# A gated recurrence laid out in four phases per head: tanh in place of sigmoid, state chains split by direction

**Profile.** One profiled execution on the slowest core, in us unless ns is written; L12 is line 12 of the kernel. 1 busy time (PEld: TensorE's weight loads), 2 busy tenths in 40 slices (PEclk: granted clock), 3 DMA queues, 4 the chain that ended last, 5 costly groups with the idle time before them and its releaser, 6 DMA issues.

```text
span 2901.1 us, 49580 instructions; the slowest of 8 cores (2827.5 to 2901.1 us)
## 1 busy us (share of the span) xinstructions
PE 1942.1 (67%) x17376; PEld 1410.4 (49%) x17376; DVE 1280.0 (44%) x3168; ACT 1034.7 (36%) x2132; POOL 1000.2 (34%) x1155
## 2 busy tenths in 40 slices
PE   7977746764564675776666656478389999999000
PEld 7974323443443333533444434333177887888000
DVE  0013546355445554255734444554433433433656
ACT  0025445555653233555645455223111111111222
POOL 0000634143333143064413432214334444443454
PEclk9999888876785787888878767567678887888555
DMA  5556775732120455666743320224354655352898
GB/s 151 152 141 187 122 132 130 103 59 44 23 48 2 165 168 153 197 124 149 148 66 63 59 52 1 80 88 167 136 230 172 222 199 187 132 198 72 265 331 308
DMA packets 109444, 393.73 MB, mean 136 GB/s; under 512 B 25485, under 2 KB 38029, under 8 KB 98064
## 3 DMA queue, kind: packets, MB, share of 16 engines
q0 software_dynamic: 44208, 188.10, 26.7%
q1 hardware_dynamic: 64992, 202.47, 22.1%
HBM read 575.19 MB, written 147.52 MB: 249 GB/s over the span
## 4 chain that ended last, share of the span: by engine, by line
PE 50%; DMA 14%; DVE 13%; ACT 11%; issue 7%; POOL 5%; SPq 1%; DVEq 0%; POOLq 0%; ACTq 0%
PE ps L400 6%; PE ps L1654 6%; PE ps L1669 5%; PE ps L1660 5%; PE ps L869 5%; PE ps L1319 5%; DMA yf<-y_pairs 4%; DMA bias<-biasg 4%; DVE Bx L964 3%; PE ps L1334 2%; POOL dm L988 2%; PE ps L880 2%; PE ps L591 2%; PE ps L602 2%; DMA wx<-wexp_bf,widx 2%
## 5 line engine op out<-in xcount | busy, mean ns | idle before, releaser
L1680 ACT ACTIVATE sa<-ps 128x512 f32<-128x512 f32 x81 | 48.4, 597 | 461.4 <-PE ps L1654 461.4
L869 PE MATMUL ps<-hT,hgw 128*128 128x512 bf16 x768 | 200.5, 414 | 4.3 <-ACT mixT L733 1.9
L988 POOL TENSOR_TENSOR dm<-Bx 128x512 f32<-128x512 f32 x64 | 73.9, 1155 | 367.1 <-DVE Bx L964 367.1
L1654 PEld LDWEIGHTS ps<-hTb,wx 128*128 128x128 bf16 x2592 | 179.9, 109 | 35.0 <-issue 34.8
L1654 PE MATMUL ps<-hTb,wx 128*128 128x128 bf16 x2592 | 187.5, 241 | 9.1 <-DMA wx<-wexp_bf,widx 7.1
L1660 PE MATMUL ps<-hTb,wx 128*128 128x128 bf16 x2592 | 183.6, 238 | 0.0
L1669 PE MATMUL ps<-wx,uT 128*128 128x512 bf16 x648 | 183.4, 435 | 0.0
L705 ACT ACTIVATE Pt<-S 128x384 bf16<-128x384 f32 (+1 forms) x256 | 138.6, 581 | 116.6 <-DVE S L816 115.6
L1716 DVE TENSOR_TENSOR uT<-sa,ps 128x256 bf16<-128x256 f32 x162 | 68.1, 421 | 251.7 <-PE ps L1660 243.9
L400 PE MATMUL ps<-scT,wst 128*128 128x3 f32 x768 | 164.0, 353 | 18.5 <-DMA wst<-w_mod 18.5
L591 PE MATMUL ps<-hT,wqk 128*128 128x512 bf16 x512 | 147.7, 427 | 41.5 <-DVE rec L829 34.0
(11 more groups left out here) (254 smaller groups left out, 4137.1 us busy)
## 6 DMA issues: line engine op xcount, KB each, us to landing
wexp_bf<-w_exp POOLq DMA_DIRECT2D x16, 3072.0 KB, 25.6
yf<-y_pairs SPq DMA_DIRECT2D x32, 1024.0 KB, 13.6
wst<-w_mod SPq DMA_DIRECT2D x12, 2048.0 KB, 10.6
bias<-biasg SPq DMA_DIRECT2D x16, 1152.0 KB, 11.0
xst<-x SPq DMA_DIRECT2D x32, 512.0 KB, 5.0
xin<-x SPq DMA_DIRECT2D x32, 512.0 KB, 5.5
x_mixed<-x SPq DMA_DIRECT2D x32, 512.0 KB, 3.3
xf<-x_mixed SPq DMA_DIRECT2D x32, 512.0 KB, 10.5
```

Source lines behind the costliest of these rows:

```text
L869: o = pe.e.matmul(pb, w[:, k, :], hT[:, k, t512(i)], start=k == 0, stop=k == 7)
L1654: o = pe.e.matmul(bank(t % 2)[:, fc * 128:(fc + 1) * 128], w[:, k * 512 + fc * 128:k * 512 + (fc + 1) * 128], h[:, k, :], start=k == 0, st ...
```

**Timings so far.**

- median of three runs: 2890.0 us (2875.64 to 2913.41)
- the profiled execution: 2902.67 us, span of its slowest core 2901.1 us
- busy share of the span: PE, DVE, ACT, POOL: 67%, 44%, 36%, 34%
- recurrence of the first sequence, core 0: from 537.5 to 940 us
- recurrence of the second sequence, core 0: from 1456.5 to 1866.5 us

**Reference program.**

```
f  = lb + (1 - lb) * sigmoid(f_pre)          # per direction; k = 1 - f, logf = log(f)
q  = silu(hg_q);  v = hg_i;  gate = silu(hg_g)
per chunk:  b = cumsum(logf)
            o = (q*exp(b)) @ S + causal(q*exp(b) , k*exp(-b)) @ v
            S = exp(b_end) * S + (k*exp(b_end - b))^T @ v
out = rms(o_forward + flip(o_backward)) * gain * silu(g)
```

**Patch.** The order of the recurrence is new, and with it some formulas.

- Sigmoid is gone: f, b and c are kept as `th` = tanh(-x/2), and the constants are changed to suit (k is (th + 1) * exp(..) with the factor (1 - lb)/2 moved into the Exp as a bias `lnh`; Ln reads `nhalf * th + omh`). The two constants and `lnh` are computed once at the start of the kernel.
- A head has four phases of four slots. Slots 0 to 3: projections f, q, c (and the backward chain of the head before). Slots 4 to 7: forward decays, with the projections v and w. Slots 8 to 11: projections b and g, with this head's own forward chain. Slots 12 to 15: backward decays, no projections.
- In a phase of decays the blocks overlap: Ln of two blocks first, then Exp of one beside Ln of a later one.
- The state chain of one direction stands alone, 16 steps at a time, in bank 3 only; the forward results are kept in `Tf` (two buffers), the backward ones in `Tr`. DVE makes 15 steps instead of 16.
- The output goes from the last quarter to the first: scores in slots 2, 3, 8, 9, sums in 4, 5, 10, 12. The squares of a quarter are one ACT instruction into `hsqb` and one DVE sum (`o_sum`), not four with a running sum.
- Projections rotate over three banks, `At` has four buffers. Exp for q is written over `dm`.
- The weight reloads (`RELOAD`) and the cast of one expert's weights move to slots 6 to 13.

```diff
-        PROJ = [("q", i) for i in range(4)] + [("g", i) for i in range(4)] + [("f", i) for i in range(4)] + [("c", 0)] + [("b", i) for i in range(4)] + [("v", i) for i in range(4)] + [("w", 0)]
-        PER_SLOT = [2, 2, 2, 2, 2, 1, 2, 1, 1, 1, 1, 1, 1, 1, 1, 1]
+        PROJ = [("f", 0), ("q", 0), ("f", 1), ("q", 1), ("f", 2), ("q", 2), ("f", 3), ("q", 3), ("c", 0),
+                ("v", 0), ("v", 1), ("w", 0), ("v", 2), ("v", 3),
+                ("b", 0), ("b", 1), ("b", 2), ("b", 3), ("g", 0), ("g", 1), ("g", 2), ("g", 3)]
+        PER_SLOT = [3, 2, 2, 2, 1, 2, 1, 1, 2, 2, 2, 2, 0, 0, 0, 0]
...
-                o = act.e.activation(sn[dr][:, t512(i)], pb, AF.Sigmoid, scale=-1.0)
+                o = act.e.activation(th[dr][:, t512(i)], pb, AF.Tanh, scale=-0.5)
...
+        def gate_phase_act(act, b, g, dr, k):
+
+            if k == 0:
+                gate_ln(act, b, g, dr, 0)
+                gate_ln(act, b, g, dr, 1)
+                ctx_ln(act, b, g, dr)
+            elif k < 3:
+                gate_exp(act, b, g, dr, k - 1)
+                gate_ln(act, b, g, dr, k + 1)
+                if k == 1:
+                    ctx_exp(act, b, g, dr)
+            else:
+                gate_exp(act, b, g, dr, 2)
+                gate_exp(act, b, g, dr, 3)
+                gin_exp(act, b, g, dr)
...
+        def gate_phase_dve(dve, b, g, dr, k):
+            if k == 0:
+                gate_scan(dve, b, g, dr, 0)
+                gate_scan(dve, b, g, dr, 1)
+                ctx_scan(dve, b, g, dr)
+            elif k < 3:
+                gate_mul(dve, b, g, dr, k - 1)
+                gate_scan(dve, b, g, dr, k + 1)
...
+            claim(pe, [3], (DVE, ("ws", b, h, dr, min(4 * qi + 3, 14))))
...
+                        if s in (6, 11):
+                            o_sum(dve, b, h, 3 if s == 6 else 1)
+                        if s == 7:
+                            o_norm(dve, b, h, 3)
+                            o_sum(dve, b, h, 2)
```

More of the change, by code:

```diff
@@ L389, in p0_act @@
             act.e.activation(scT[:], scT[:], AF.Silu).then_inc(*done(ACT, "scT"))
+            act.wait_ge(*when(DVE, "oml"))
+            act.e.activation(lnh[:], oml[:], AF.Ln, scale=0.5).then_inc(*done(ACT, "lnh"))
             V.here(ACT, "end", "p0")
@@ L1121, in hg_act, with o_turn @@
+        def o_turn(pe, b, h, qq):
+            pe.wait_ge(*when(DVE, "ohn", b, h, qq))
+            claim(pe, [7], (ACT, ("mixh", b, h, qq)))
+            for c in range(4):
+                o = pe.e.transpose(bank(7).bitcast(BF16)[:, c * 128:(c + 1) * 128], ohn[qq % 2][:, c, :], ident16[:])
+            o.then_inc(*done(PE, "oturn", b, h, qq))
         def hg_act(act, b):
@@ new lines, in o_sum, with o_norm @@
+        def o_sum(dve, b, h, qq):
+            dve.wait_ge(*when(ACT, "hsq", b, h, qq))
+            p = out_before(h, qq, 2)
+            if p:
+                dve.wait_ge(*when(DVE, "ohn", b, *p))
+            dve.e.reduce_sum(hss[qq % 2][:], hsqb[:].rearrange("p (t c) -> p t c", c=128), AX.X).then_inc(*done(DVE, "hsum", b, h, qq))
+        def o_norm(dve, b, h, qq):
+            dve.wait_ge(*when(ACT, "hrstd", b, h, qq))
+            dve.wait_ge(*when(ACT, "hge", b, h, group("g", qq)))
+            p = out_before(h, qq, 2)
+            if p:
+                dve.wait_ge(*when(PE, "oturn", b, *p))
+            for c in range(4):
+                o = dve.e.scalar_tensor_tensor(ohn[qq % 2][:, c, :], bank(OUT_BANK[qq])[:, c * 128:(c + 1) * 128], hss[qq % 2][:, c:c + 1], sgt[h % 2][:, 4 * qq + c, :], ALU.mult, ALU.mult)
+                o.then_inc(*(done(DVE, "ohn", b, h, qq) if c == 3 else done(DVE)))
@@ new lines, in hg_pool, with carried @@
+            V.here(POOL, "end", ("hg", b))
+        def carried(pool, b, h, dr, qi):
+            for i in range(4 * qi, 4 * qi + 4):
+                c = chunk(dr, i)
+                pool.wait_ge(*when(ACT, "gin", b, h, dr))
+                pool.wait_ge(*(when(DVE, "ws", b, h, dr, i - 1) if i else when(DVE, "s0", b, h, dr)))
+                if dr and h:
+                    pool.wait_ge(*when(PE, "out", b, h - 1, 0))
+                if not dr and h >= 2:
+                    pool.wait_ge(*when(PE, "out", b, h - 2, 0))
+                dst = Tr[:, c, :] if dr else Tf[h % 2][:, c, :]
+                pool.e.tensor_scalar(dst, Ws[dr][i % 4][:], gin[h % 2][dr][:, c:c + 1], None, ALU.mult).then_inc(*done(POOL, "tb", b, h, dr, i))
```

511 lines of the change are left out of this document (268 added, 243 removed).

**Estimate beforehand.** Waits, mainly in the decays' ring through four engines, bound the recurrence. Full iterations fall from 95.4 to 78.5 us, 17 less; with first (9.5) and last (9), 69.5 per sequence, 139 for two: 2902.7 to 2764 us, range 2708 to 2830.

**After the run.** The kernel now needs 4.3% less time.

The changed kernel took 2757.3 us (median of four runs, 2727 to 2764), the kernel before 2882.8 in four runs beside it: ratio 0.957, 95% interval 0.946 to 0.967. The prediction was 2764 us (2708 to 2830), faster.

The account below looks back on a forecast made before the run.

Parts of the forecast that it names:

- rival 2: Phases of decays, B and D: blocks overlap less than walked, each 4 us longer, 64 in all, 2828 us; 17%.
- A: From the last ke of the iteration before to the end of group c, on PE: 18.0 us.
- B: From the end of c to the last ke of the forward decays, output pieces delaying the last four Exps: 22 us.
- C: From the last ke of the forward decays to the end of g3, on PE, one cold group: 19 us.
- D: From the end of g3 to the last ke of the backward decays, as B without PE work: 19.5 us.
- First iteration: First iteration of a sequence, without output pieces in B: 66.4 us against 76, 9.5 less.
- Last iteration: Last iteration of a sequence, 16 Tb on POOL where there were 32: 31 us against 40, 9 less.
- The loads: ACT's table loads fall from 9 to 4 per full iteration, 6.4 us of ACT; no drain counted on top.
- 1: Tanh and Silu don't share a table, so A holds 9 loads: some 3 us per head, 2788 us; 10%.
- 3: The granted clock falls earlier or further in the recurrence: 30 to 50 us more, 2805 us; 10%.
- 4: PE stays at half clock through A and C: 106 against 95 us per iteration, 2988 us; 4%.
- rival 5: Output's pieces fall into gaps and o_norm doesn't delay the Exps: B and D 3 us less each, 2716 us; 12%.

**Why the prediction was right, and where its steps were off.**

**Waits bound it, and the blocks one after another were the largest.** Right, and now shown: without the overlap 56 of 72 us are gone. I had priced rival 2 (half of the slack kept) at 64 us for two sequences; all of the overlap is worth 112.

**The sum.** I said 69.5 us per sequence; it is 72.4. By phases: A 18.0, measured 18.9; B 22, measured 21.1; C 19, measured 16.9; D 19.5, measured 18.3. Together 78.5 against 75.2, so three full iterations were 10 us too dear (12 by the rows of core 1). The first was too cheap, 66.4 against 69.6, and the last as well, 31 against 35. The errors go both ways and mostly cancel, which is luck. The closeness of 2764 to 2757 is luck once more: the base of 2902.7 was 20 us above the median of before beside the changed kernel (2882.8), and the kernel gained 20 less than its two stages. The same 139 us from 2882.8 would have given 2744.

- *A: missed in its step.* "PE has done f0 ahead" is wrong. I had seen f0 in the slot before but not the output turn ahead of it on PE, which waits 2.9 us for the normalization. What came of it was small (0.9 us). ACT's chain of carried decays, copy, load, f0 and kT I had left out: with the turn moved alone A stays as it is, and with its copy moved too, or f0 made quick, A is 1.2 and 1.8 us shorter.
- *B: right in its mechanism.* The normalization and the sums of the output do stand ahead of the last four Exps while dm 2 is ready, and moving the Exps ahead made B 1.2 us shorter per head, 6.4 for the sequence with what else moved. I had walked to 17.6 us for their start and added 1; measured they start 18.2 us after the end of c. POOL's reloads just fitted: dm 3 began at 634.96, 0.16 us after its scan had ended, where I had counted 2 us to spare.
- *C: the term mis-sized.* I counted one cold group and 1.8 us of wait. PE waited 2.6 us, but the group behind it took 1.73: after B, in which PE was busy for 15.3 of 20 us at 0.91, no group of C was slow, and the clock of C is 1.00. The slow group that I had put there stands in B (631.54, 3.47 us). The rest of the miss is the work of C itself, 14.2 us where I had 15.5.
- *D: 1.2 us too much.* It is the same walk as B's, without PE, and my extra microsecond for dm was not needed: dm took 1052 ns on average, not 1155.
- *First iteration: 3.2 too little.* I gave phase A 9 bare groups at full speed; the first of them is slow (3.4 us), as in the earlier trace rows, and A takes 17.1 for 15.6, B 18.9 for 17.5, D 17.8 for 17.0; C is 0.5 under.
- *Last iteration: 4 too little.* PE's turns and state matmuls wait 1.8 us each for the chain of the states, and the output of the last quarters goes one by one through sum, Ln, Exp and normalization. The single bank 3 is not hidden here; the walk had it, but not the copy of the output's turn ahead of the first kT.

**The loads.** 16 in the four heads of a sequence, 4 per full iteration, as I said. The Trainium skill's page "ScalarE: Activation LUTs", section "What ACT_TABLE_LOAD costs", would have a switch cost its load and some 1.38 us of drain on top. In this trace the instruction behind a load starts as it ends (load at 640.03 for 1.28, th at 641.33), and nine more loads per head cost 3.8 us in all. That rule does not hold in this kernel, and the sum without it was the right one.

**The rivals.** 1 fell: tanh and silu share a table here; its price (3 us per head) was close to the 3.8 measured. 2 fell. 3 fell: the clock is 0.86 to 0.89 in full iterations of the first sequence, where before it was 0.77, and 0.69 in the second; the second sequence's stage is as long as the first's now (median of 8 cores 329.5 against 329.3). The low clock was no trait of the second sequence before either: cores 2 and 3 had their long stage in the first (417.8 and 420.1 us against 399.8 and 401.7), and cores 4 to 7 in neither (400 to 402). 4 fell: one or two groups are slow at the start of A and one at the end of B, and none in C. 5 went a third of the way: B and D are 2.1 us under the forecast together, not 6. The way that rival 5 described is the one that the further kernels took.

**The signs.** The loads, the pairs of scans and the slow first group came as said. Full iterations took 73.0 to 75.3 us and not 76 to 81, and the last 35 and not 31. A has PE busy throughout but a clock of 0.90, C a clock of 1.00 but PE busy for 0.85 of it; the second group of A takes 2.4 us and not 1.75.

**The wrong sign that I named**, a stage outside that grows, can't be ruled in or out: the experts of core 1 took 586 us in the profiled execution, 18 more than any core before, while those of die 1 took 511 to 527.

**What to carry to other kernels.**

When a ring through several engines is late, first look at what stands between one block's step and the next block's first step in each in-order queue: queueing the producers of two blocks ahead of the consumers of the first gave more than all savings of work together. Moving one instruction out of the way gains nothing while the next step of its chain stays in the way on another engine: the output's turn moved alone gave nothing, turn and copy together 4 us. And what is added to an in-order queue delays all behind it: the matmuls that keep the clock up gave 1.8 us in A and took up to 3.9 in D. So follow a chain over every engine that it passes before moving a part of it. And cut a kernel's result by stage: stages that the change doesn't touch vary by more than 20 us, and a gain of 145 showed as 125.

**What the hardware showed that I had not expected.**

- Matmuls that compute nothing kept the clock up (f0 1.89 us for 3.62, A 17.0 us for 18.8) and still made the stage 2.8 us longer, since one group of them was slow itself (3.55 us) and the turns and copies behind it came late.
- A VectorE addition of 128x1 (the context's end, L1045) took 0.90 us right behind a scan, each of 8 times; copies of the same size took 0.14. It stands in B's queue once per head, and I did not look further.
- The experts' stage goes by pairs of cores: in all 13 traces the two of a pair are within 22 us of each other; the shortest pair has 506 to 532 us and the longest 553 to 612, once 740 and 758. What sets it stays open.
